# A hybrid encoder block on one core: waits regrouped in the input norm, the routing, the expert prologue and the final rows

**Profiler page.** The page is one execution under the profiler, slowest core; times in us unless marked ns, Lnnn a source line. Parts: engine busy times, 40 slices in busy tenths (PEclk is TensorE's granted clock), DMA queues, the critical chain, the costliest instruction groups (busy, mean ns, idle before and its releaser), DMA issues.

```text
span 863.6 us, 12952 instructions
## 1 busy us (share of the span) xinstructions
PE 810.2 (94%) x4131; PEld 675.1 (78%) x4131; DVE 576.9 (67%) x713; ACT 487.4 (56%) x613; POOL 198.3 (23%) x178
## 2 busy tenths in 40 slices
PE   3989999999999989999999995699999999999995
PEld 2988888888888768888887884578888888888874
DVE  3446696787776943333332445978998989989895
ACT  5435647548557612222222356188788887888863
POOL 5010362343523511111111000313222232221130
PEclk9999999999999999999999998699999999999998
DMA  6561211231221133333332993289999999999985
GB/s 176 171 201 49 75 49 49 73 97 42 58 70 49 49 98 97 97 97 97 95 97 78 343 334 123 77 311 351 373 377 371 373 377 375 377 373 357 336 174 162
DMA packets 139783, 162.53 MB, mean 188 GB/s; under 512 B 9464, under 2 KB 85344, under 8 KB 139760
## 3 DMA queue, kind: packets, MB, share of 16 engines
q1 hardware_dynamic: 134288, 150.18, 51.9%
q0 software_dynamic: 5472, 12.07, 5.0%
HBM read 154.36 MB, written 15.73 MB: 197 GB/s over the span
## 4 chain that ended last, share of the span: by engine, by line
PE 65%; issue 19%; DVE 7%; POOL 2%; SPq 2%; ACT 2%; DMA 1%; DVEq 0%; ACTq 0%; POOLq 0%
PE pj L1930 20%; PE pj L1675 14%; PE s_ps L1942 10%; PE pj L1663 3%; PE s_ps L1716 2%; PE po_ps L1740 2%; POOL gated_sum L677 2%; DVE lru_w L1298 2%; PE po_ps L1741 2%; PE pj L1918 1%; PE pj L1760 1%; PE pj L1765 1%; PE po_ps L1959 1%; PE po_ps L1728 1%; DVE w_lo L1150 1%
## 5 line engine op out<-in xcount | busy, mean ns | idle before, releaser
L1516 DVE TENSOR_TENSOR e_lo<-e_raw,e_hi 128x2048 fp32r<-128x2048 f32 x96 | 218.2, 2289 | 27.8 <-ACT e_hi L974 25.9
L974 ACT ACTIVATE e_hi<-e_raw 128x2048 fp32r<-128x2048 f32 x96 | 181.6, 1912 | 16.8 <-PE pj L1930 16.1
L1150 DVE TENSOR_TENSOR w_lo<-w_raw,w_hi 128x1024 fp32r<-128x1024 f32 x71 | 95.7, 1358 | 84.6 <-ACT w_hi L777 84.2
L777 ACT ACTIVATE w_hi<-w_raw 128x1024 fp32r<-128x1024 f32 x72 | 74.8, 1051 | 81.7 <-PE pj L1675 68.1
L1930 PE MATMUL pj<-e_hi,chunk_xT_hi 128*128 128x512 f32 x256 | 102.6, 401 | 2.5 <-DVE chunk_xT_lo L1522 1.9
L1675 PE MATMUL pj<-nT_hi,w_hi 128*128 128x512 f32 x256 | 102.1, 399 | 0.6 <-DVE w_lo L1150 0.6
L1675 PE MATMUL pj<-nT_lo,w_hi 128*128 128x512 f32 x256 | 101.5, 396 | 0.0
L1675 PE MATMUL pj<-nT_hi,w_lo 128*128 128x512 f32 x256 | 100.8, 394 | 0.0
L1930 PE MATMUL pj<-e_lo,chunk_xT_hi 128*128 128x512 f32 x256 | 100.7, 393 | 0.0
L1930 PE MATMUL pj<-e_hi,chunk_xT_lo 128*128 128x512 f32 x256 | 100.7, 393 | 0.0
L1930 PEld LDWEIGHTS pj<-e_hi,chunk_xT_hi 128*128 128x128 f32 x256 | 48.7, 190 | 12.9 <-DVE chunk_xT_lo L1522 2.3
(11 more groups left out here) (353 smaller groups left out, 1700.6 us busy)
## 6 DMA issues: line engine op xcount, KB each, us to landing
e_raw<-in_moe_w_gate_dram SPq DMA_DIRECT2D x32, 1024.0 KB, 10.6
e_raw<-in_moe_w_up_dram SPq DMA_DIRECT2D x32, 1024.0 KB, 11.5
e_raw<-in_moe_w_down_dram SPq DMA_DIRECT2D x32, 1024.0 KB, 11.8
w_raw<-in_w_in_dram SPq DMA_DIRECT2D x88, 256.0 KB, 3.4
y_rows<-rec SPq DMA_DIRECT2D x8, 512.0 KB, 5.4
w_raw<-in_w_attn_branch_dram SPq DMA_DIRECT2D x16, 256.0 KB, 4.0
w_raw<-in_w_rec_branch_dram SPq DMA_DIRECT2D x16, 256.0 KB, 3.0
w_raw<-in_w_out_dram SPq DMA_DIRECT2D x16, 256.0 KB, 4.6
```

The source lines that it names most:

```text
L777: nc.scalar.activation(w_hi[s][:, :, :], w_raw[s][:, :, :], ACT.Copy).then_inc(w_hi_ok[s], 1)
L974: nc.scalar.activation(e_hi[k % CONV][:, :], e_raw[k % RAW][:, :], ACT.Copy).then_inc(e_hi_ok, 1)
L1150: V_.tensor_tensor(w_lo[s][:, :, :], w_raw[s][:, :, :], w_hi[s][:, :, :].bitcast(F32), ALU.subtract).then_inc(w_lo_ok[s], 1)
L1516: V_.tensor_tensor(e_lo[k % RAW][:, :], e_raw[k % RAW][:, :], e_hi[k % CONV][:, :].bitcast(F32), ALU.subtract).then_inc(e_lo_ok, 1)
```

**Starting point.**

| what | before |
|---|---|
| device time, median of 3 | 864.63 us |
| profiled execution: time, span | 865.48 us, 863.6 us |
| TensorE matmul busy | 810.2 us, 94% |
| VectorE busy | 576.9 us, 67% |
| ScalarE busy | 487.4 us, 56% |
| granted TensorE clock: 520 to 530 us | 1.00 |
| granted clock: 530 to 534, 534 to 550, 550 to 556 us | 0.75, 0.50, 0.51 |
| TensorE matmul busy in 530 to 534, 534 to 540, 540 to 546 us | 0.00, 3.01, 0.55 us |
| DMA engines' busy share, 582 to 600 us | 0.97 |

**Computes.**

```python
h = concatenate([meta, x])                         # (528, 1024)
n = rms_norm(h, norm_mix_g)
z = n @ w_in                                       # q | k | v | xr | yr | gate logits
attn = banded_window_attention(q, k, v, sink) @ w_attn_branch   # |t-s| <= 128, ALiBi, meta keys, sink
xc = centred_depthwise_conv(xr, conv_w, conv_b)
rec = (rg_lru(xc, forward) + rg_lru(xc, backward)) * gelu(yr) @ w_rec_branch
h = h + (sigmoid(ga) * attn + sigmoid(gr) * rec) @ w_out
n2 = rms_norm(h, norm_ffn_g)
# top group of 4, then top 2 of its 4 experts; 16 experts, hidden width 512
h = h + sum over e of gates[:, e] * ((silu(n2 @ w_gate[e]) * (n2 @ w_up[e])) @ w_down[e])
return rms_norm(h, final_norm_g)[16:]
```

**Patch.**

- Input norm: sum of squares, root and scaling are made per tile (first tile, meta rows, then the other tiles). Meta rows are transposed by themselves into another bank and split by VectorE in one piece; each block of 128 features has one bank of 512 token columns. The first k product takes block k as soon as it is split. TensorE runs 14 matmuls on constants ahead of the first transpose.
- The stores of zeros are issued by ScalarE after the k and v stage; the mixer's ScalarE part no longer waits for them at its head but ahead of the first GeLU.
- The meta keys are stored a second time behind the others, so each score block is one column range (three matmuls) in place of two ranges for query blocks 3 and 4.
- First branch run: the split of weight unit 3 is moved into the row of activation splits.
- Expert units 0 and 1 are split during the output runs into `e_hi_first`, which lies where raw units 8 and 9 go; these two are loaded once the first two units are used. Dummy matmuls (`keep_clock`) are put into the routing. `slot_weights` comes before `slot_ids`, and the pair weight takes in the norm's scale.
- Final rows: most of the last chunks' matmuls come earlier; the residual of tile 3 is added by TensorE, and the tile is normalised from PSUM and stored in two halves.

```diff
@@ -165,7 +166,7 @@
     X = Region(X_AT, CONST_AT).put("resid", [P, TT, D])
     cr = Region(CONST_AT, R1)
     ident = cr.put("ident", [P, P])
...
@@ -438,8 +441,10 @@
     NT = (nT_hi, nT_lo)
 
     S_W = {1: 272, 2: 400, 3: 400, 4: 272}
-    S_ND = {1: 0, 2: 272, 3: 272, 4: 672}
-    S_K = {1: 16, 2: 16, 3: 144, 4: 272}
+    S_ND = {1: 0, 2: 272, 3: 288, 4: 688}
+    S_K = {1: 0, 2: 0, 3: 144, 4: 272}
+    S_META = {1: 0, 2: 0, 3: 384, 4: 256}
+    S_TOK = {1: META, 2: META, 3: 0, 4: 0}
...
@@ -481,10 +486,6 @@
         sp.dma_start(bias_r[:, 0:N_G], b_group[0].partition_broadcast(P)).then_inc(wrt_in, 16)
         sp.dma_start(bias_r[:, N_G:N_G + N_E], b_router[0].partition_broadcast(P)).then_inc(wrt_in, 16)
 
-        sp.wait_ge(zero_ok, 1)
-        for c in range(2 * TT):
-            sp.dma_start(y_dram[c * P:(c + 1) * P, :].rearrange("p (a t) -> p a t", a=2),
-                         rec[0:P, 0:2, :]).then_inc(y_zeroed, 16)
         with sp.Fori(0, 4) as it:
...
@@ -530,7 +531,7 @@
             for n in range(3 * (it - 2), 3 * (it - 1)):
                 load_expert_unit(n, expert_unit(n)[0])
             out_units(it)
-        for n in range(UNITS, RAW - 2):
+        for n in range(UNITS, RAW - 4):
             load_expert_unit(n, expert_unit(n)[0])
         n2_v = n2_dram.rearrange("(i p) d -> p i d", p=P)
         for it in range(TT):
@@ -542,6 +543,9 @@
         sp.sem_inc(flush, 1)
         load_expert_unit(RAW - 2, expert_unit(RAW - 2)[0])
         load_expert_unit(RAW - 1, expert_unit(RAW - 1)[0])
+        for n in range(2):
+            sp.wait_ge(e_used, n + 1)
+            load_expert_unit(RAW - 4 + n, expert_unit(RAW - 4 + n)[0])
         sp.wait_ge(table_ok, 1)
         more = sp.value_load(table[0:1, MAXC + 2:MAXC + 3], min_val=N_E // 2 - 2, max_val=MAXC // 2 - 2)
 
...
         sp.dma_start(gfin[:, :], final_norm_g.partition_broadcast(P)).then_inc(gfin_in, 16)
-        for i in range(TT):
+        for i in range(TT - 1):
             sp.wait_ge(fo_ok, i + 1)
             sp.dma_start(out[0, i * P:(i + 1) * P, :], fo[:, i, :]).then_inc(out_done, 16)
-        sp.wait_ge(out_done, 16 * TT)
+        for d in range(2):
+            sp.wait_ge(fo_ok, TT + d)
+            sp.dma_start(out[0, (TT - 1) * P:TT * P, d * FF:(d + 1) * FF], fo[:, TT - 1, d * FF:(d + 1) * FF]
+                         ).then_inc(out_done, 16)
+        sp.wait_ge(out_done, 16 * (TT + 1))
 
 
     @block.gpsimd
...
@@ -754,19 +763,36 @@
 
 
         act.wait_ge(const_ok, 1)
...
-        for i in range(TT):
-            act.wait_ge(x_in[i], 16)
-            ins = nc.scalar.activation(junk[:, :], X[:, i, :], ACT.Square, accum_out=stat[:, 0, i:i + 1])
-            ch.link(ins) if i < TT - 1 else ins.then_inc(ssq_ok, 1)
-            if i == 0:
+        warm_sqrt(warm[:, :])
+        def first_square(n):
+
+            i = NORM1_COLS[n]
+            after(act, ssq_ok, n)
+            if i == TT:
                 act.wait_ge(meta_in, 16)
-                ch.link(nc.scalar.activation(junk[0:META, :], msb[:, :], ACT.Square,
-                                             accum_out=stat[0:META, 0, TT:TT + 1]))
-        act.wait_ge(var_ok, 1)
-        nc.scalar.activation(stat[:, 2, :], stat[:, 1, :], ACT.Sqrt).then_inc(std_ok, 1)
-        act.wait_ge(rstd_ok, 1)
-        nc.scalar.activation(mn[:, :], msb[:, :], ACT.Copy, scale=stat[0:META, 0, TT:TT + 1]).then_inc(mn_ok, 1)
+                nc.scalar.activation(junk[0:META, :], msb[:, :], ACT.Square, accum_out=stat[0:META, 0, TT:TT + 1]
+                                     ).then_inc(ssq_ok, 1)
+            else:
+                act.wait_ge(x_in[i], 16)
+                nc.scalar.activation(junk[:, :], X[:, i, :], ACT.Square, accum_out=stat[:, 0, i:i + 1]
+                                     ).then_inc(ssq_ok, 1)
+
+        def first_root(n):
+
+            i = NORM1_COLS[n]
+            act.wait_ge(var_ok, n + 1)
+            nc.scalar.activation(stat[:, 2, i:i + 1], stat[:, 1, i:i + 1], ACT.Sqrt).then_inc(std_ok, 1)
+
+        first_square(0)
+        first_square(1)
+        first_root(0)
+        first_square(2)
+        first_root(1)
+        first_square(3)
+        first_root(2)
+        first_square(4)
+        first_root(3)
+        first_root(4)
 
         def split_hi(phase, u, it=0):
 
@@ -778,11 +804,10 @@
 
         split_hi("kv", 0)
         for k in range(KT):
-            act.wait_ge(nt_full, k + 1)
+            act.wait_ge(nt_full, k + 2)
             if k == 0:
                 act.wait_ge(gain_ok, 1)
-            nc.scalar.activation(nT_hi[:, k, 0:400], nt_ps(k, 0)[:, 0:400], ACT.Copy, scale=g12[:, 0, k:k + 1])
-            nc.scalar.activation(nT_hi[:, k, 400:T], nt_ps(k, 1)[:, 0:P], ACT.Copy, scale=g12[:, 0, k:k + 1]
+            nc.scalar.activation(nT_hi[:, k, META:T], pj[:, k % 4, :], ACT.Copy, scale=g12[:, 0, k:k + 1]
                                  ).then_inc(nT_hi_ok, 1)
         split_hi("kv", 1)
...
@@ -810,7 +836,10 @@
                                  ).then_inc(v_rows_ok, 1)
         ch.close()
 
-        act.wait_ge(y_zeroed, 16 * 2 * TT)
+        act.wait_ge(zero_ok, 1)
+        for c in range(2 * TT):
+            act.dma_start(y_dram[c * P:(c + 1) * P, :].rearrange("p (a t) -> p a t", a=2),
+                          rec[0:P, 0:2, :]).then_inc(y_zeroed, 16)
         with act.Fori(0, 4) as it:
             ch.body(it, 6)
             r = act.snap(it * 2)
...
@@ -951,10 +981,13 @@
                 act.wait_ge(rec_ok, KT)
                 for k in range(KT):
                     nc.scalar.activation(rec_hi[:, k, :], rec[:, k, :], ACT.Copy).then_inc(br_hi_ok, 1)
+                    if k == 2:
+                        split_hi("branch", 3, m)
             after(act, m2_ok, m)
             made(act, "branch", 1, m)
             nc.scalar.activation(g_sb[:, :, :], pj[:, 0:2, :], ACT.Tanh, scale=0.5).then_inc(gate_ok, 1)
-            split_hi("branch", 3, m)
+            if not is_const(m):
+                split_hi("branch", 3, m)
             split_hi("branch", 4, m)
             split_hi("branch", 5, m)
             act.wait_ge(ms_ok, m + 1)
@@ -969,7 +1002,7 @@
         def split_unit_hi(k, p=0):
 
             act.wait_ge(ew_in[k % RAW], p * 16 + (k // RAW + 1) * 16)
-            if k >= CONV:
+            if k > CONV + 1 or not is_const(p):
                 act.wait_ge(e_used, p * RAW + (k - (CONV - 1)))
             nc.scalar.activation(e_hi[k % CONV][:, :], e_raw[k % RAW][:, :], ACT.Copy).then_inc(e_hi_ok, 1)
 
@@ -990,6 +1023,11 @@
             nc.scalar.activation(junk2[:, j0:j0 + c1 - c0], X[:, i, c0:c1], ACT.Square,
                                  accum_out=stat2[:, col, i:i + 1]
                                  ).then_inc(ssq_ok, 1)
+
+        def first_unit_hi(k):
+
+            act.wait_ge(ew_in[k], 16)
+            nc.scalar.activation(e_hi0[k][:, :], e_raw[k][:, :], ACT.Copy).then_inc(e_hi_ok, 1)
 
         for it in range(4):
             if it == 3:
@@ -1011,22 +1049,25 @@
                 if it and j == 0:
                     n2_hi(2 * it - 2)
                     n2_hi(2 * it - 1)
+                if it >= 2 and j == 0:
+                    first_unit_hi(it - 2)
         n2_hi(KT - 2)
         act.wait_ge(h_ok, KT)
         n2_hi(KT - 1)
         for i in range(TT):
             sum_squares(i, 6 * P, KT * P, 3)
-        act.wait_ge(var_ok, 2)
+        act.wait_ge(var_ok, NORM1 + 1)
         nc.scalar.activation(stat2[:, 2, :], stat2[:, 1, :], ACT.Sqrt).then_inc(std_ok, 1)
         act.wait_ge(lg_mm, KT)
...
+        for k in range(2, CONV):
             split_unit_hi(k)
         act.wait_ge(gd_ok, 1)
         nc.scalar.activation(gex[:, :, :], gex[:, :, :], ACT.Exp).then_inc(gexp_ok, 1)
         act.wait_ge(ed_ok, 1)
         nc.scalar.activation(ediff[:, :], ediff[:, :], ACT.Exp).then_inc(eexp_ok, 1)
+        split_unit_hi(CONV)
 
 
...
@@ -1107,12 +1147,16 @@
 
 
         def final_ssq(i):
-            act.wait_ge(hf_ok, i + 1)
-            nc.scalar.activation(F[0][:, i, :], X[:, i, :], ACT.Square, accum_out=stat3[:, 0, i:i + 1]
-                                 ).then_inc(ssq_ok, 1)
+            if i == TT - 1:
+                act.wait_ge(part_full, TT)
+                rows = part_ps[i].rearrange("p h d -> p (h d)")
+            else:
+                act.wait_ge(hf_ok, i + 1)
...
 
+        def first_var(n):
+
+            i = NORM1_COLS[n]
+            dve.wait_ge(ssq_ok, n + 1)
+            V_.tensor_scalar(stat[:, 1, i:i + 1], stat[:, 0, i:i + 1], 1.0 / D, EPS, ALU.mult, ALU.add
+                             ).then_inc(var_ok, 1)
+
+        def first_norm(n):
+
+            i = NORM1_COLS[n]
+            dve.wait_ge(std_ok, n + 1)
+            V_.reciprocal(stat[:, 0, i:i + 1], stat[:, 2, i:i + 1]).then_inc(rstd_ok, 1)
+            dve.wait_ge(rstd_ok, n + 1)
+            if i == TT:
+                dve.wait_ge(meta_in, 16)
```

(204 more changed lines are left out.)

49 lines of the change are left out of this document (25 added, 24 removed).

**Predicted.** The prediction took TensorE, busy for 94% of the span, to bound the kernel. Its terms 4 + 2.7 + 4.8 + 4 + 8 + 2.5 = 26 us came off 864.6 us; it predicted 838.5 us, range 831 to 847 us.

**After the run.** Faster: a run takes 2.5% less time than it did.

The changed kernel took 843.0 us, the median of four runs (841.42 to 843.18), against 864.11 us for the kernel before beside it: a ratio of 0.9752, with an interval of 0.9735 to 0.9769, so 21.1 us less. The profiled execution took 841.42 us, with a span of 839.7 us, 23.9 us shorter than the span before.

The account below looks back on a forecast made before the run.

Parts of the forecast that it names:

- Scores: Query blocks 3 and 4 in the mixer: three matmuls in place of six save 0.3 us on each of 16 scores, 4.8 us.
- Stores of zeros: Off the loading queue, they no longer delay the first mixer weights; the 2.7 us wait ahead of the value transposes goes.
- Branch stage: Weight split moved ahead of the recurrent blocks removes the one 4.0 us wait of TensorE; 4 us.
- Routing: Ahead of and in first expert products: 4.40 us of VectorE splits, 2.5 us faster products, 1 us other work; together 8 us.
- Start: Before the first products: norm per tile about 2 us, eight meta transposes off the chain 1.7 us; together 4 us.
- End: Final rows: the last tile's VectorE add of 1.22 us goes, half the final gather matmuls move into waits; 2.5 us.
- The way to be slower: ScalarE's eight store issues delay its weight splits and two later expert loads starve a DMA-busy stage: 870 us; chance slower 0.02.

**Why the prediction was right in its sum and wrong in two of its steps.**

The main cause of the measured 21.1 us (864.11 to 843.0 us) is time in which TensorE stood idle, or ran at half its clock behind an idle stretch. It was taken out ahead of the first expert products (9.7 us) and in the first branch run (5.8 us). At the start, the chain up to the first k product became 5.6 us shorter. By the spans (863.6 and 839.7 us) these three stages give 9.7 + 5.8 + 5.6 = 21.1 us of 23.9 us. The prediction was 838.5 us, from a sum of 26 us; the time lies in its range of 831 to 847 us. That the sum comes so near the 23.9 us is partly luck. Two of its terms, 7.5 us together, yielded 1.3 us at most, and the four others, 18.5 us together, gave 22.5 us, so that misses of 6.2 and 4.0 us went against each other.

**Scores: wrong.** The prediction took 0.3 us off each of 16 scores, 4.8 us, since TensorE bounds the kernel. The scores did become that much shorter (0.56 us for a 400-column score, as worked out), but the four mixer runs took 231.4 us against 231.8 us. In each run TensorE now waits twice 0.3 to 0.4 us for ScalarE ahead of the transposes of the probabilities (2.9 us in all), for the exponentials and for the copy of the attention rows, and ahead of three of the runs 0.3 us more for a weight split. With the scores in two column ranges put back alone those waits vanish and the kernel takes 843.25 us: the saving was worth nothing. The step that failed is the reading that TensorE, busy for 94% of the span, bounds the kernel, so that each column it no longer streams is time gained: other engines were ready just in time, and the first tenths taken off TensorE became waits for them.

**Stores of zeros: wrong.** The prediction gave 2.7 us for a wait that the stores caused, and held that the 12 us of products would cover their issue on ScalarE. The wait went (0.2 us is left), but ScalarE spends 8.7 us on issuing the eight stores, its weight split comes late, and TensorE waits 2.0 us for it. With the stores put back on the sync queue alone the kernel takes 842.2 us, no more than the changed kernel's 843.0 us. The products do cover most of the issue, not all of it. The Trainium skill, "DMA: Bandwidth & Descriptors", section "Issuing engines are not separate DMA queues", says that transfers run on the same 16 engines whoever issues them, and that only the issuing time on a sequencer is saved. The two traces agree: a store landed in a median of 5.4 us before and 5.9 us after, and its issue took 1.17 us on one engine and 1.23 us on the other.

**Branch stage: right, undersized.** The prediction removed the 4.0 us wait for the fourth weight's split. In the kernel before, the products behind that wait ran at a granted clock of 0.51 over 3.3 us, each 0.63 us in place of 0.39 us:

```profile
306.68 0.71 PE L1675 MATMUL pj<-rec_hi,w_hi 128*128 128x512 f32 x1 [4.00 <-DVE w_lo L1150]
307.18 0.63 PE L1675 MATMUL pj<-rec_lo,w_hi 128*128 128x512 f32 x1
```

This was in the trace and not in the sum. The stage gained 5.8 us; with only this split put back behind the activation splits, the branch runs take 6.0 us longer and the kernel 849.9 us.

**Routing: right, undersized.** The prediction had 4.4 us for two VectorE splits moved out of the chain, and 2.5 and 1 us for TensorE at its full clock; the stage gave 9.7 us. The first expert product now comes 10.6 us after the rank product (the small matmul that counts each token's rank within its expert) in place of 16.0 us, and the first down product 19.8 us after that in place of 24.1 us. With the two splits put back alone the kernel takes 848.72 us, 5.7 us more, and without the dummy matmuls in the routing 846.86 us, 3.9 us more. Both kernels scatter by 4 us from run to run, and by their ratios to the kernel before they lose 2.9 and 1.7 us; the profiles are clearer. From the rank product to the first down product the two cost 7.4 and 4.0 us. That is more than 9.7 us together, since slower first expert products, 2.5 and 2.4 us, are in both: the splits put back bring an idle stretch of 4.5 us which the dummies do not reach. The splits cost nothing where they went: the output runs and logits take 67.0 us against 67.1 us. The Trainium skill, "TensorE: Matmul & The Clock Gate", section "Part 1: The HAM clock gate (the "warmup" mystery)", says that the default state is throttled and activity releases it. This trace agrees: without the dummies the granted clock is 0.50 to 0.53 from 520 to 541 us, with them 0.84 to 1.00.

**Start: right, undersized.** The prediction had 4 us from the norm per tile and from eight meta transposes fewer in the chain; the first k product came 5.6 us sooner. The 14 matmuls on constants, which the sum left out, make the first sixteen transposes follow each other every 0.14 us in place of 0.23 us. Without them the first k product came at 20.9 us, against 19.7 to 20.8 us in the six profiled kernels that have them, so they are worth 1 us there at most; in the whole time it can't be seen (843.58 us without them). How the rest divides between the norm per tile and the new order of transposes was not tried.

**End: right in direction, oversized.** The prediction had 2.5 us. From the first down product to the end the kernel gained 1.7 - 0.3 = 1.4 us. The gain is in the last chunks, where the waits of TensorE for VectorE (0.65 and 0.63 us) are gone. Behind the last down product nothing was gained: the stretch is 18.0 us against 17.7 us. TensorE waits 1.9 us there for the additions of stored rows. From 795 to 829 us the chain that ended last is mostly such transfers (6.73, 12.56 and 9.65 us), where in the kernel before it was TensorE's products, so the matmuls that were moved ahead had to wait for the transfers. That the transfers set this end is read from the chain and was not tried by itself.

**The way to be slower** came in one half and not in the other. ScalarE's store issues did hold up a weight split, for 2.0 us. But after two loads were moved behind the first products, TensorE has no wait for an expert weight, though a load of 1 MB now lands in 14 to 15 us in place of 10.6 to 11.8 us.

**What to carry to other kernels.**

Price a wait of TensorE with what follows it: a 4 us wait cost 5.8 to 6 us here, because the products behind it ran at half the clock. Where several engines are each just in time, columns taken off TensorE come back as waits, so look for the slack of the engines it hands over to before counting the columns. Moving the issue of transfers to another engine's program is paid in that engine's time; ask what that engine has to deliver next. When an instruction takes far longer than its size explains, look what the other engines ran until the moment it ended.

**What the runs showed of the hardware.**

- The row of the granted clock can read 1.00 where matmuls run at the slower rate. Without the dummies at the start it reads 1.00 from 13 us on, while sixteen transposes of 128x128 take 3.67 us, and 2.24 us with them. The Trainium skill, "TensorE: Matmul & The Clock Gate", section "Seeing it yourself", says that trace events of the clock have been observed to be unreliable; at the start this trace agrees, so go by the pitch of like matmuls there.
- The granted clock can fall after the wait is over. With the split of the first branch run's fourth weight unit put back, the first products behind the 4.02 us wait took 0.40 us at a granted clock of 0.91, and those from 301.5 us on 0.63 us at 0.50.
- The same dummy matmuls did not give the same clock each time. In the 7 us around their second group in the routing the granted clock was 0.84 in the changed kernel, and 0.67 in that same kernel with the branch split put back, where TensorE was busy for 6.98 of 7.00 us. In the changed kernel and in the four others that keep the dummies and have no long wait between them and the expert products, the next eleven expert products behind the first still took 0.39 to 0.40 us each; without the dummies they took 0.63 us.
- A VectorE instruction can look slow while it waits for GpSimd. In the changed kernel the cast of the 16 meta columns (128x128 elements) took 1.78 us, more than the 1.23 us of a subtraction of 128x1024. With the expert splits put back (below, the last three rows; POOL is GpSimd, DVE is VectorE, ACT is ScalarE), the same cast took 0.23 us, and the small subtraction behind it 2.32 us in place of 0.29 us:

```profile
13.54 2.90 POOL L629 TENSOR_TENSOR w_lo<-w_raw,w_hi 128x1024 fp32r<-128x1024 f32 x1 [2.65 <-ACT w_hi L803]
14.73 1.78 DVE L1213 CAST nT_hi<-meta_T 128x128 fp32r<-128x128 f32 x1
...
14.33 0.23 DVE L1213 CAST nT_hi<-meta_T 128x128 fp32r<-128x128 f32 x1
14.36 2.40 POOL L629 TENSOR_TENSOR w_lo<-w_raw,w_hi 128x1024 fp32r<-128x1024 f32 x1 [4.08 <-ACT w_hi L803]
14.59 2.32 DVE L1214 TENSOR_TENSOR nT_lo<-meta_T,nT_hi 128x128 fp32r<-128x128 f32 x1
```

In the traces of the changed kernel and of all six others made from it, the long one of the two ends 0.07 to 0.15 us after GpSimd's subtraction of the first weight unit. No run took that subtraction away, so this is read from the traces. The wait lies ahead of VectorE's split of the first block, for which TensorE waits 1.65 us in the changed kernel.
- The start is not the same in each execution, and this wait is a part of it: with only the scores changed, GpSimd's subtraction began at 14.42 us in place of 13.54 us, and the first k product came at 20.8 us in place of 19.9 us.
